# A decoder trunk on eight cores: halo and sample rows ride as a fifth row of prompt passes 1 and 3, sample states in pass 2

## The chip, the cores and the metric

One Trainium2 chip, all 8 cores, each with its own 16 of the 128 sample sequences and its own eighth of the prompt; the cores exchange nothing. The metric is the device time in microseconds (us) of the slowest core, median over runs.

## The reference, cut to what matters

One decoder layer. A combined projection feeds softmax attention over a window of 128 (plus 16 meta tokens and a sink) and a gated linear recurrence with a 128x128 state for each of 8 heads; both are gated, merged, projected, normalised, and go through a feed-forward part with a causal convolution of width 3. It is computed for a prompt of 16384 tokens and for a sample group of 128 sequences with 8 new tokens each, which bring their own caches and their own recurrent states.

```python
def trunk_layer(x, attn_fn, hgrn_fn, conv_buf, lb, w_in_l, norm_g_l, w_out_l, ...):
    qa, ka, va, hq, hf, hi, hg, ga, gb = split_columns(x @ w_in_l)
    o_attn, attn_state = attn_fn(qa, ka, va)
    q, k, v, log_f = hgrn_gates(hq, hf, hi, lb)
    o_hg, hg_state = hgrn_fn(q, k, v, log_f)
    o_hg = rms_norm(o_hg, norm_g_l) * jax.nn.silu(hg)
    merged = jax.nn.sigmoid(ga) * o_attn + jax.nn.sigmoid(gb) * o_hg
    x = layer_norm(DEEPNORM_ALPHA * x + merged @ w_out_l, ln1_g_l, ln1_b_l)
    ffn_out, conv_state = conv_ffn(x, conv_buf, w_up_l, conv_w_l, conv_b_l, w_down_l)
    x = layer_norm(DEEPNORM_ALPHA * x + ffn_out, ln2_g_l, ln2_b_l)
def hgrn_sample(q, k, v, log_f, s0):          # S = exp(lf) S + k v ; o = q S
def conv_ffn(x, conv_buf, ...):               # u, val = x @ w_up ; gelu(conv(u)) * val @ w_down
```

## The kernel before, in words

A core handles 2048 prompt tokens in four passes of 512 (stages 1 to 4, four rows of 128 tokens each). Ahead of them stands stage 0 with 640 columns: 512 tokens ahead of the core's share, of which the last 128 are the halo (row 3: the window's keys, and the convolution's last two tokens), and the core's 128 sample tokens (row 4). What each engine does and in what order is written out by hand: `step_order` (L67) makes one list of (stage, step) pairs, and all five engine programs (`pe_program`, `act_program`, `dve_program`, `pool_program` L1431, `sp_program` L1536) walk that list in order, so an engine that waits holds back everything that stands behind it on that engine.

**Weights.** 34 units of 128x8x512 (1,024 KB in bf16): F 4, KV 1, Q 2, HI 2, HG 2, GB 2, GA 2, O 2, UP 11, DN 6. Three slots `wbuf` hold them; at unit i the load of unit i+2 is issued. A unit in `CAST` is loaded from the f32 array `W` by POOL's queue, which converts it (L1440), and SP stores the bf16 form into `Wb` (L1581); later uses are plain loads from `Wb` by SP (L1554). A unit in `CONVERTED` (the 11 UP units) goes from DRAM to DRAM (L1484), one at a time, at steps in stages 0 and 1, each waiting for the one before. So stage 0 casts 17 units, stage 1 loads those 17 and the 11 UP units plainly and casts the 6 DN units.

**Stage 0.** `begin(0)`: F, KV, Q for 640 columns. `mixers(0)`: HI for five rows, then GA, HG, GB for rows 3 and 4, with the halo's attention, the sample's attention (`satt`, 4 steps), the recurrence's update over the four 128-token blocks, then 16 steps `sb`: for each q, one of the core's 16 sequences, the state (8 heads, 128x8x128 f32, 512 KB) is loaded (L1571; four buffers), copied to bf16 by ACT (L1062), multiplied by PE (8 products of 8 columns, L726, and 8 of 128 columns, L734), updated by DVE in 8 instructions (L1308) and stored (L1624). `first_merge`: output projection and LN1 of rows 3 and 4, woven with the F units of stage 1; then their x1 is put into DRAM (`x1Tk`, `x1k`) and brought back in pass 1's merge.

**A pass.** `begin` (KV, F, Q and the decay chains `lna`, `lnb`, mostly woven into the pass before), `mixers` (HI, then GA, GA, HG, GB, HG, GB, each 4 row blocks of 8 matmuls of 512 columns; beside them the steps of attention and recurrence; `mrg` L1326 to L1332 merges a row on DVE), `merge` (output projection `wo`, L1338, LN1, L1145 to L1161, transposes), `up` (11 units, 44 chunks of 8 matmuls), `down` (6 units, 4 rows, woven with the next pass's F units). In pass 1's `up` each chunk comes twice: 512 columns for the prompt, 128 or 130 for stage 0 (128 sample columns, and with "u" the two halo columns); in pass 1's `down` each unit has a fifth row, the sample.

**POOL's queue** issues the casts, the x loads (`load_x`: stage 1 at stage 0's unit O0) and the caches (at Q0, L1446 to L1449) and computes small things between. **SP's queue** issues stores, plain loads, tokens for the residual, states. LN parameters (2.6 MB, L1608, L1610) go out at stage 0's step kd.

Of the kernel before, what the change touches and what calls it, by code (L numbers as in the profile page):

```python
# [66 lines left out]
def step_order():  # L67

# [8 lines left out]
    def rows(st):  # L77
        return [0, 1, 2, 3] if st else [3, 4]

    def f_unit(st, i):  # L80
        put(st, ("unit", U_F + i))
        for h in (2 * i, 2 * i + 1):
            put(st, ("hf", h), ("hq", h))
# [14 lines left out]
    def weave(st, a, b):  # L98

        for n in range(max(len(a), len(b))):  # L100
            if n < len(a):
                put(st, *a[n])
            if n < len(b):
                put(st, *b[n])

    def begin(st):

        if st == 0:
            f_unit(st, 0)
            f_unit(st, 1)  # L110
# [4 lines left out]
        f_unit(st, 2)  # L115
        f_unit(st, 3)
# [4 lines left out]
    def mixers(st):  # L121
        dense = []
        for half in range(2):
            dense += [[("unit", U_HI + half)] * (n == 0) + [("hi", half, j)] for n, j in enumerate(range(4 if st else 5))]
        for kind, u, half in (("ga", U_GA, 0), ("ga", U_GA, 1), ("hg", U_HG, 0), ("gb", U_GB, 0), ("hg", U_HG, 1), ("gb", U_GB, 1)):
            dense += [[("unit", u + half)] * (n == 0) + [(kind, half, j)] for n, j in enumerate(rows(st))]
        items = [(j, k) for j in (range(4) if st else (3,)) for k in range(4)]
# [3 lines left out]
        if st:  # L131
            heads = [s for m in range(4) for s in ([("hga", m)], [("hgo", m), ("hgu", m)])]
            rest = back[8:] + [[("av",) + items[-1]]]
            back = back[:8] + [s for pair in zip(heads, rest) for s in pair] + rest[len(heads):]
            for n in range(4):
                back[n].append(("ket", 4 + n))
        else:
            back += [[("av",) + items[-1], ("hgu", 0)]] + [[("satt", n)] for n in range(4)]
            back = [[("ket", h)] for h in range(4, 8)] + [[] for _ in range(4)] + back + [[("hgu", 1)], [("hgu", 2)], [("str",), ("hga", 3)]]
            back += [[] for _ in range(len(dense) - len(back))] + [[("hgo", 3), ("hgu", 3), ("hga", 4)]]  # L140
            back += [[("sb", b)] for b in range(16)] + [[("hgo", 4)]]
        if st == 2:
            put(0, ("ln2s", 4), ("ln2m", 4), ("ln2", 4))
        back.insert(0, [])
        for n in range(max(len(dense), len(back))):
            if st > 1 and n % 4 and n < 16:
                put(st - 1, (("ln2s", "ln2m", "ln2")[n % 4 - 1], n // 4))
            if n < len(dense):
                put(st, *dense[n])
            if n < len(back):  # L150
                put(st, *back[n])
            if st and n in (29, 31):
                put(st, ("mrg", (n - 29) // 2))

    def merge(st, nxt):

        if not nxt:
# [17 lines left out]
        put(st, ("unit", U_O + 1), ("wo", 0, 1), ("ln1", 0))
        put(nxt, kv[2])
        put(st, ("wo", 1, 1), ("xb", 0), ("ln1", 1))
        put(nxt, kv[3])
        put(st, ("wo", 2, 1))
        put(nxt, *u0, q0[0])  # L180
        put(st, ("xtr", 0), ("xb", 1), ("ln1", 2), ("wo", 3, 1), ("xb", 2), ("ln1", 3))
        put(nxt, q0[1])
        put(st, ("xtr", 1))
        put(nxt, *q0[2:])
        put(st, ("xtr", 2), ("xb", 3))
        put(nxt, *u1, *q1[0:3])
        put(st, ("xtr", 3))
        put(nxt, q1[3])

    def first_merge():  # L190

        put(0, ("unit", U_O), ("mrg", 3), ("mtr", 3), ("mrg", 4), ("wo", 3, 0), ("mtr", 4), ("wo", 4, 0))
        put(0, ("unit", U_O + 1), ("wo", 3, 1), ("ln1", 3), ("wo", 4, 1), ("ln1", 4))
        f_unit(1, 0)
        put(0, ("xb", 3), ("xtr", 3))
        f_unit(1, 1)
        put(0, ("xb", 4), ("xtr", 4))

    def up(st):
        both = (0, 1) if st == 1 else (st,)  # L200
        for ci, (kind, m) in enumerate(UP_CHUNKS):
            if ci % 4 == 0:
                put(st, ("unit", U_UP + ci // 4))
            for s in both:
                put(s, (kind, m))
            for s in both:
                if kind == "u" and m:
                    put(s, ("gelu", m - 1))
                if kind == "u" and m == NFF - 1:
                    put(s, ("gelu", m))  # L210

    def down(st, nxt):
        def dn(g):
            put(st, ("unit", U_DN + g), *[("dn", g // 3, g % 3, j) for j in rows(st)])

        def dn_first(g):
            if st == 1:
# [9 lines left out]
        f_unit(nxt, 0)  # L227
        f_unit(nxt, 1)
        a, b = ln_steps(0), ln_steps(4)
        for g in (0, 1, 2):  # L230
            put(st, ("unit", U_DN + g))
            dn_first(g)
            for n, j in enumerate(rows(st)):
                put(st, ("dn", 0, g, j))
# [6 lines left out]
        for g in (3, 4, 5):  # L241
            put(st, ("unit", U_DN + g))
            dn_first(g)
            for n, j in enumerate(rows(st)):
                put(st, ("dn", 1, g - 3, j))
# [4 lines left out]
    mixers(0)  # L250
    first_merge()
# [18 lines left out]
CAST = {(0, u) for u in range(U_UP)} | {(1, u) for u in range(U_DN, NU_W)}  # L270
CONVERTED = list(range(U_UP, U_DN))
CONVERT = dict(zip([(st, s) for st, s in ORDER if s[0] == "unit" and (
# [1506 lines left out]
```

## Time and profile before

| | |
|---|---|
| median of 3 runs (range) | 1576.14 us (1575.55 to 1607.95) |
| the profiled execution's own time | 1577.29 us |
| its span, slowest core (core 4) | 1576.3 us |
| the other cores | 1549.7 to 1575.3 us |
| PE busy, mean granted clock on core 4 | 1296.3 us (82%), 0.916 |

The span is what the rows add up to; the profiled execution's own time is 1.0 us longer than it. A time in a row is counted from the span's start. Granted clock 1.00 is TensorE's upper level (2.4 GHz), 0.50 the lower (1.2 GHz). "DMA share" is the mean busy share of the core's 16 DMA engines.

### The profile page before, as it was taken

Reading aid. Unit: us, or ns where it says so; the run is one execution under the profiler, and the core shown is the slowest. Engines: PE = TensorE matmul, PEld = TensorE weight load, DVE = VectorE, ACT = ScalarE, POOL = GpSimd, SP = SyncE. Lnnn points to the kernel's source line nnn. Section 1 sums busy time; section 2 is a strip of 40 time slices with the busy share of each in tenths; the row PEclk is TensorE's granted clock in tenths of the full one; section 3 lists DMA queues with packets and bytes.
Section 4 is the critical chain, followed back from the end, with each engine's and each line's share of the span. In section 5 each row is a group of like instructions: output and inputs, shape, how many; then the busy total and the mean of one; then the engine's idle time right before and its main releaser. Section 6 shows DMA issues by size and latency. Waiting matters only on the chain.

```text
span 1576.3 us, 27154 instructions; the slowest of 8 cores (1549.7 to 1576.3 us)
## 1 busy us (share of the span) xinstructions
PE 1296.3 (82%) x8540; PEld 645.4 (41%) x8540; DVE 966.2 (61%) x1942; ACT 735.9 (47%) x1322; POOL 183.3 (12%) x250
## 2 busy tenths in 40 slices
PE   3565763566887899999998999989889999886996
PEld 2342432322343455544444444444444444442442
DVE  1441356534645868667678576767766577776755
ACT  2453232234664366543763554467355445734530
POOL 1130010102103000023030001212100021210001
PEclk9787675677998999999999999999999999997998
DMA  9999949977994533497524334495334444332442
GB/s 164 230 206 208 201 103 283 196 198 148 157 174 109 190 110 135 115 220 199 171 97 168 136 149 161 151 209 166 135 142 161 148 150 156 110 127 82 153 161 107
DMA packets 63996, 251.72 MB, mean 160 GB/s; under 512 B 8066, under 2 KB 29698, under 8 KB 40914
## 3 DMA queue, kind: packets, MB, share of 16 engines
q1 hardware_dynamic: 51762, 206.12, 38.9%
q0 software_dynamic: 12096, 43.88, 19.5%
q8 instruction: 73, 1.20, 0.3%
q14 instruction: 65, 0.53, 0.1%
HBM read 249.92 MB, written 59.40 MB: 196 GB/s over the span
## 4 chain that ended last, share of the span: by engine, by line
PE 54%; DVE 15%; DMA 14%; issue 9%; ACT 5%; POOL 1%; DVEq 1%; ACTq 0%; SPq 0%; POOLq 0%
PE pb L554 30%; PE pb L561 11%; PE pb L880 7%; DMA sb_wbuf<-W 6%; DMA Wb<-W 3%; DMA sb_wbuf<-Wb 2%; DVE sb_stat L1145 2%; DVE sb_S L1277 1%; DVE sp_x L1328 1%; DMA Wb<-sb_wbuf 1%; DVE sp_gt L1203 1%; ACT sb_tg L990 1%; PE pb L571 1%; DVE sp_rg L1326 1%; DVE sb_xe L1241 1%
## 5 line engine op out<-in xcount | busy, mean ns | idle before, releaser
L554 PE MATMUL pb<-sp_ke,sb_wbuf 128*128 128x512 bf16 x1408 | 314.1, 381 | 1.5 <-ACT sp_ke L1090 1.5
L554 PEld LDWEIGHTS pb<-sp_ke,sb_wbuf 128*128 128x128 bf16 x1408 | 136.5, 98 | 159.1 <-issue 5.1
L561 PE MATMUL pb<-sb_wbuf,sb_xTb 128*128 128x512 bf16 (+1 forms) x576 | 133.1, 380 | 12.7 <-ACT sb_v_st L970 12.7
L561 PE MATMUL pb<-sb_wbuf,sp_xTb 128*128 128x512 bf16 (+1 forms) x576 | 130.2, 373 | 0.0
L990 ACT ACTIVATE sb_tg<-pb 128x512 f32<-128x512 f32 x108 | 64.3, 595 | 134.9 <-PE pb L561 105.8
L554 PE MATMUL pb<-sb_xTb,sb_wbuf 128*128 128x512 bf16 x416 | 103.7, 409 | 18.4 <-DMA sb_xTb<-xT 5.4
L1107 ACT ACTIVATE sp_rg<-pb 128x512 f32<-128x512 f32 x88 | 52.6, 598 | 126.0 <-PE pb L554 121.0
L1241 DVE TENSOR_TENSOR sb_xe<-sb_xe,sb_masks 128x512 bf16<-128x512 bf16 x136 | 69.0, 525 | 60.5 <-ACT sb_xe L1019 58.1
L880 PE MATMUL pb<-sb_wbuf,sb_xe 128*128 128x512 bf16 x448 | 99.0, 379 | 1.5 <-DMA sb_wbuf<-Wb 1.5
L554 PE MATMUL pb<-sp_xTb,sb_wbuf 128*128 128x512 bf16 x416 | 94.3, 379 | 6.7 <-ACT sp_ke L1090 2.8
L561 PE MATMUL pb<-sb_wbuf,ss_xTw 128*128 128x512 bf16 (+1 forms) x200 | 58.0, 450 | 38.3 <-DMA sb_wbuf<-W 27.0
L1377 DVE SCALAR_TENSOR_TENSOR sp_rg<-sp_rg,sb_cw 128x512 f32<-128x512 f32 (+1 forms) x110 | 73.9, 672 | 20.9 <-ACT sp_rg L1110 18.5
L561 PEld LDWEIGHTS pb<-sb_wbuf,sb_xTb 128*128 128x128 bf16 x576 | 53.9, 100 | 68.4 <-issue 17.9
L1379 DVE SCALAR_TENSOR_TENSOR sp_rg<-sp_rg,sb_cw 128x512 f32<-128x512 f32 (+1 forms) x110 | 73.8, 671 | 12.2 <-DVE sp_rg L1377 0.9
L561 PE MATMUL pb<-sb_wbuf,sp_kb 128*128 128x512 bf16 x256 | 63.2, 395 | 14.7 <-ACT sp_kb L1070 9.4
L561 PEld LDWEIGHTS pb<-sb_wbuf,sp_xTb 128*128 128x128 bf16 x576 | 52.9, 98 | 54.2 <-issue 1.7
L1492 POOL CAST sp_bufA<-sp_gt 128x512 bf16<-128x512 f32 x32 | 26.8, 837 | 401.8 <-DVE sp_gt L1193 401.8
L1019 ACT ACTIVATE sb_xe<-pb 128x512 bf16<-128x512 f32 x136 | 73.4, 597 | 0.0
L554 PEld LDWEIGHTS pb<-sb_xTb,sb_wbuf 128*128 128x128 bf16 x416 | 42.2, 104 | 74.4 <-issue 34.9
L554 PE MATMUL pb<-ss_xTw,sb_wbuf 128*128 128x256 bf16 (+1 forms) x272 | 43.2, 327 | 35.7 <-DMA sb_wbuf<-W 31.6
L1110 ACT ACTIVATE sp_rg<-pb,sb_cb,sb_cw 128x512 f32<-128x512 f32 x88 | 68.0, 773 | 0.0
L880 PEld LDWEIGHTS pb<-sb_wbuf,sb_xe 128*128 128x128 bf16 x448 | 43.8, 98 | 54.6 <-issue 2.0
(264 smaller groups left out, 2195.8 us busy)
## 6 DMA issues: line engine op xcount, KB each, us to landing
sb_wbuf<-Wb SPq DMA_DIRECT2D x130, 1024.0 KB, 5.4
sb_wbuf<-W POOLq DMA_DIRECT2D x23, 1024.0 KB, 15.0
Wb<-sb_wbuf SPq DMA_DIRECT2D x23, 1024.0 KB, 11.7
Wb<-W POOLq DMA_DIRECT2D x11, 1024.0 KB, 13.0
sb_xe<-xtok SPq DMA_DIRECT2D x34, 256.0 KB, 5.2
y<-sp_x SPq DMA_DIRECT2D x16, 512.0 KB, 3.0
ss_s0f<-s SPq DMA_DIRECT2D x8, 512.0 KB, 5.7
ss_kTc<-s SPq DMA_DIRECT2D x8, 512.0 KB, 5.1
```

Source lines behind the costliest of these rows:

```text
L554: ins = pe.matmul(pb[b][:, 0:n], lhsT=w[:, k, c4 * 128:(c4 + 1) * 128], rhs=rhs(k), start=(k == 0), stop=(k == 7))
L561: ins = pe.matmul(pb[b][0:m, a:512], lhsT=lhs(k), rhs=w[:, k, a:512], start=(k == 0), stop=(k == 7))
L880: ins = pe.matmul(pb[b][:, :], lhsT=t["hT"][m][:, jr:jr + 128], rhs=w[U_DN + 3 * chh + kg][:, kq, :], start=(m == 0), stop=(m == NFF - 1))
L990: act.activation(out=tg[n % 2][:], in_=pb[bank(kind, st, half, j)][:, :], func=AF.Tanh, scale=0.5).then_inc(*G["tg"].up(st, kind, half, j))
L1019: act.activation(out=eT[n % 3][:, h2, :], in_=pb[bank("sc", st, j, k, h2)][:, :], func=AF.Exp).then_inc(*G["eT"].up(st, j, k, h2))
L1107: act.activation(out=t["uc"][m % 2][:, 2:514], in_=pb[b][:, :], func=AF.Copy).then_inc(*G["uc"].up(st, m))
L1110: act.activation(out=t["ct"][m % 2][:], in_=pb[b][:, :], func=AF.Identity, scale=cw[:, m, 2:3], bias=cb[:, m:m + 1]).then_inc(*G["ct"].up( ...
L1145: dve.bn_stats(out=stat6[n][:, hh, :], in_=src[:, hh * 512:(hh + 1) * 512]).then_inc(*G["ln_bn"].up(which, st, j, hh))
L1241: ins = dve.tensor_tensor(out=e, in0=e, in1=masks[:, mi:mi + 2, :].unsqueeze(2).broadcast_to([128, 2, 2, 128]), op=ALU.mult)
L1377: dve.scalar_tensor_tensor(out=co, in0=u1, scalar=cw[:, m, 1:2], in1=co, op0=ALU.mult, op1=ALU.add).then_inc(*G["conv1"].up(st, m))
L1379: dve.scalar_tensor_tensor(out=co, in0=u0, scalar=cw[:, m, 0:1], in1=co, op0=ALU.mult, op1=ALU.add).then_inc(*G["conv"].up(st, m))
L1492: pool.tensor_copy(out=t["qq"][:, h, :, :].rearrange("p m (a t) -> p m a t", t=64)[:, :, 0:3:2, :], in_=qv).then_inc(*G["q_d"].up(st, h))
```

## The change

Of stage 0 there remain the projections F, KV, Q and HI, the attention of both rows and the recurrence's updates and outputs. What follows for its two rows is done later: the halo row's gates, output projection and LN1 as a first, fifth row of pass 1, the sample row's as that of pass 3, with `up` and `down` of the sample in pass 3 too. In pass 1's `up` the two halo columns get a chunk of their own (`uh`, 8 matmuls of 2 columns, 22 times). What the late rows need (x, om, o, and for the states q, ke, v, A) is put into DRAM by SP (`keepx`, `keep`) and brought back (`bringx`, `bring`, `sbk`). The 16 state blocks are spread over pass 2, four slots for each: 8 slots in the end of its mixers, 8 in its merge, 44 in its up, the rest at once behind it; there are two state buffers instead of four, one bf16 copy instead of two, and a store has to be done before the buffer is loaded anew. Stage 0 casts 9 units; pass 1 casts the other 25 (GA, HG, GB, O, UP, DN) on loading; nothing is converted from DRAM to DRAM. The caches and x of stage 1 are loaded at Q1, in that order, and the LN parameters at pass 1's KV unit. Pass 1's first two F units are the filler of the sample's attention.

```diff
+HOST = {3: 1, 4: 3}
+EXTRA = {1: 3, 3: 4}
+SSTATE = 2
...
+    def state_slots():
+        out = []
+        for q in range(16):
+            out.append([("sbl", q + 1)] * (0 < q < 15) + [("sbp", q)])
+            out.append([("sb", q)])
+            out.append([("sbu", q)])
+            out.append([])
+        return out
...
+    def first_mixers():
+        dense = []
+        for half in range(2):
+            dense += [[(0, ("unit", U_HI + half))] * (n == 0) + [(0, ("hi", half, j))] for n, j in enumerate(range(5))]
+        dense += f_unit(1, 0) + f_unit(1, 1)
+        items = [(3, k) for k in range(4)]
+        back = [[("ket", h)] for h in range(4, 8)] + [[("keepx",)]]
...
+        back += [[("av",) + items[-1], ("hgu", 0)], [("satt", 0)], [("hgu", 1), ("satt", 1)], [("hgu", 2), ("satt", 2)], [("hga", 3), ("satt", 3)],
+                 [("hgo", 3), ("hgu", 3)], [("str",), ("hga", 4)], [("keep",)]]
...
+        rows = ([(0, ex)] if ex else []) + [(st, j) for j in range(4)]
         for kind, u, half in (("ga", U_GA, 0), ("ga", U_GA, 1), ("hg", U_HG, 0), ("gb", U_GB, 0), ("hg", U_HG, 1), ("gb", U_GB, 1)):
-            dense += [[("unit", u + half)] * (n == 0) + [(kind, half, j)] for n, j in enumerate(rows(st))]
+            dense += [[(st, ("unit", u + half))] * (n == 0) + [(s, (kind, half, j))] for n, (s, j) in enumerate(rows)]
...
+            if n == base and ex:
+                put(0, ("mrg", ex))
+            if n in (base + 1, base + 3):
+                put(st, ("mrg", (n - base) // 2))
...
     def up(st):
-        both = (0, 1) if st == 1 else (st,)
+        other = {1: "halo", HOST[4]: "sample"}.get(st)
         for ci, (kind, m) in enumerate(UP_CHUNKS):
             if ci % 4 == 0:
                 put(st, ("unit", U_UP + ci // 4))
+            if other == "halo" and kind == "u":
+                put(0, ("uh", m))
+            both = (0, st) if other == "sample" else (st,)
...
+            state_slot(st, 1)
+        if st == SSTATE:
+            while slots:
+                state_slot(st, 1)
+            put(0, ("hgo", 4))
...
-            if st == 1:
+            if st == HOST[4]:
                 put(0, ("dn", g // 3, g % 3, 4))
...
-CAST = {(0, u) for u in range(U_UP)} | {(1, u) for u in range(U_DN, NU_W)}
-CONVERTED = list(range(U_UP, U_DN))
...
+CONVERTED = []
+CAST = {(0, u) for u in range(U_HG)} | {(1, u) for u in range(U_HG, NU_W) if u not in CONVERTED}
...
+            s0f = [bufA[:, 4096 + 2048 * i:6144 + 2048 * i].bitcast(F32).rearrange("p (h d) -> p h d", d=128) for i in range(2)]
+            s0b, kem, qs4, ke4, hv4, oiT = [bufA[:, 8192 + 1024 * i:9216 + 1024 * i].rearrange("p (h d) -> p h d", d=128) for i in range(6)]
...
+            def sample_state(q, ring, first):
+                b = fill(first, ("inter", q), G["oiT"], q)
+                pe.wait_ge(*G["s0b"].at(q))
...
+                elif kind == "sbp":
+                    act.wait_ge(*G[f"s0f{q % 2}"].at(q))
+                    if q > 0:
+                        act.wait_ge(*G["mm_inter"].at(q - 1))
+                    act.activation(out=s0b, in_=s0f[q % 2], func=AF.Copy).then_inc(*G["s0b"].up(q))
+                elif kind == "sbu":
+                    act.wait_ge(*G["mm_inter"].at(q))
+                    act.activation(out=oiT[:, :, q * 8:q * 8 + 8], in_=pb[bank("inter", q)][:, 0:64]..., func=AF.Copy)
...
-                    if st == 0 and s[1] == U_O:
-                        pool.wait_ge(*G["tr_s"].at())
+                    if st == 0 and s[1] == U_Q + 1:
+                        load_cache(0)
+                        load_cache(1)
                         load_x(1)
...
             def load_state(q):
-                if q > 3:
-                    sp.wait_ge(*G[f"hs{q % 4}"].at(q - 4))
-                sp.dma_start(out=s0f[q % 4][:], in_=s0_d[:, q, :, :]).then_inc(*G[f"s0f{q % 4}"].dma(q))
+                if q > 1:
+                    sp.wait_ge(*G[f"hs{q % 2}"].at(q - 2))
+                sp.dma_start(out=s0f[q % 2], in_=s0_d[:, q, :, :]).then_inc(*G[f"s0f{q % 2}"].dma(q))
...
+                elif kind == "sbk":
+                    sp.wait_ge(*G["mm_hgO"].at(SSTATE, 3, 1))
+                    sp.wait_ge(*G["keep"].at("ats"))
+                    load_state(0)
+                    for i, tile in enumerate((qs4, ke4, hv4)):
+                        sp.dma_start(out=tile.rearrange("p h d -> p (h d)"), in_=ks_d[i]).then_inc(*G["sbk"].dma(i))
+                    sp.dma_start(out=ATs[0][:].rearrange("p a q -> p (a q)"), in_=ks_d[3]).then_inc(*G["sbk"].dma("ats"))
+                    load_state(1)
+                elif kind == "sbl":
+                    load_state(s[1])
+                elif kind == "sbu":
+                    q = s[1]
+                    sp.wait_ge(*G["s_state"].at(q, 7))
+                    sp.dma_start(out=hs_d[q].rearrange("h k v -> k h v"), in_=s0f[q % 2]).then_inc(*G[f"hs{q % 2}"].dma(q))
```

## Rows read from the trace of the kernel before

**Rows 1.** The page: span, busy time, and the DMA share in 40 slices.

```profile
span 1576.3 us, 27154 instructions; the slowest of 8 cores (1549.7 to 1576.3 us)
...
PE 1296.3 (82%) x8540; PEld 645.4 (41%) x8540; DVE 966.2 (61%) x1942; ACT 735.9 (47%) x1322; POOL 183.3 (12%) x250
...
DMA  9999949977994533497524334495334444332442
```

**Rows 2.** Stretches: us, busy (count) of PE, PEld, DVE, ACT, POOL, clock, DMA, GB/s.

```profile
4.50:133.00 128.50, 64.28 (x432) 40.91 (x432) 43.88 (x99) 46.34 (x89) 23.67 (x46) 0.83 1.03 204
...
228.30:285.40 57.10, 20.54 (x256) 16.56 (x257) 39.11 (x139) 16.93 (x18) 0.00 (x0) 0.51 0.88 254
...
562.00:659.00 97.00, 96.93 (x710) 54.85 (x711) 76.13 (x218) 60.43 (x156) 0.00 (x0) 1.00 0.34 124
659.00:735.50 76.50, 76.50 (x368) 35.10 (x367) 47.59 (x82) 29.05 (x48) 17.96 (x21) 1.00 0.92 218
...
879.50:955.60 76.10, 76.06 (x353) 34.54 (x354) 50.97 (x106) 40.18 (x67) 0.00 (x0) 1.00 0.41 151
```

**Rows 3.** The chain that ended last, in order of time: start us, us, what.

```profile
94.90 37.99 DMA sb_wbuf<-W
...
562.07 111.47 PE pb L554 x776
...
879.54 91.67 PE pb L554 x424
...
1166.30 91.67 PE pb L554 x424
...
1446.09 78.63 PE pb L554 x352
```

**Rows 4.** PE in order of time, up to pass 1's gates.

```profile
163.13 3.57 PE L561 MATMUL pb<-sb_wbuf,ss_xTw 128*128 128x512 bf16 x8 [5.61 <-DMA sb_wbuf<-W]
...
209.26 3.31 PE L561 MATMUL pb<-sb_wbuf,ss_xTw 128*128 128x512 bf16 x8
...
228.66 0.34 PE L726 MATMUL pb<-ss_bufA,ss_gt 128*128 128x8 bf16 x8 [2.32 <-ACT ss_gt L1062]
...
346.88 3.61 PE L554 MATMUL pb<-sb_xTb,sb_wbuf 128*128 128x512 bf16 x16 [1.48 <-ACT ss_ke L1090]
...
401.99 3.62 PE L561 MATMUL pb<-sb_wbuf,sb_xTb 128*128 128x512 bf16 x16
...
479.83 0.27 PE L641 MATMUL pb<-sp_hv,sb_ATs 128*128 128x128 bf16 x1 [12.12 <-ACT sb_eM L1010]
```

**Rows 5.** DMA queues over the span, and issues with median us to landing.

```profile
q1 hardware_dynamic: 51762, 206.12, 38.9%
q0 software_dynamic: 12096, 43.88, 19.5%
...
y<-sp_x SPq DMA_DIRECT2D x16, 512.0 KB, 3.0
ss_s0f<-s SPq DMA_DIRECT2D x8, 512.0 KB, 5.7
...
hs<-ss_s0f SPq DMA_DIRECT2D x8, 512.0 KB, 4.5
```

**Rows 6.** DVE in order of time: pass 2's merge, first and last instruction of the chain.

```profile
829.85 1.22 DVE L1326 TENSOR_TENSOR sp_rg<-sp_rg,sp_gt 128x1024 f32<-128x1024 bf16 x1
...
872.59 1.28 DVE L1161 SCALAR_TENSOR_TENSOR sp_x<-sp_x,sb_rs,sb_lnp 128x1024 f32<-128x1024 f32 x1 [0.17 <-DVE sp_x L1152]
```

**Rows 7.** PE in order of time: the first matmul behind up, passes 1 and 2.

```profile
659.56 4.70 PE L554 MATMUL pb<-sp_xTb,sb_wbuf 128*128 128x512 bf16 x21
...
957.24 9.01 PE L554 MATMUL pb<-sb_xTb,sb_wbuf 128*128 128x512 bf16 x41
```

**Rows 8.** DVE: masking ke for a state; eight 128x128 updates of the prompt's state.

```profile
L1301 DVE TENSOR_SCALAR ss_kb<-ss_ke,ss_rowmask x16: 478/481/484, 228.0 to 283.3; 128x1024 bf16<-128x1024 bf16 x16
...
814.34 2.15 DVE L1277 SCALAR_TENSOR_TENSOR sb_S<-sb_S,sb_dec,pb 128x128 f32<-128x128 f32 x8
```

More of the change, by code:

```diff
@@ L104, in weave, with state_slot @@
                 put(st, *b[n])
+    def state_slots():
[6 more added lines that the diff above has]
+        return out
+    slots = state_slots()
+    def state_slot(st, late=0):
+        if st == SSTATE and slots:
+            put(0, *[s + (late,) if s[0] == "sb" else s for s in slots.pop(0)])
     def begin(st):
         if st == 0:
-            f_unit(st, 0)
-            f_unit(st, 1)
+            put_f(st, 0)
+            put_f(st, 1)
         ku, kd, vu, kv = keys(st)
@@ L190, in first_merge @@
[L190 to L197, printed above, removed]
+        at(0, "mtr")
+        for n, (s, j) in enumerate(rows):
+            if n < 3:
+                put(nxt, (kd[1], kv[0], kv[1])[n])
+            if n < 2:
+                put(st, ("mrg", n + 2))
+            put(s, ("wo", j, 0))
+            at(n + 1, "mtr")
+            state_slot(st)
@@ new lines, in merge @@
+        put(st, ("unit", U_O + 1))
+        fill = [[kv[2]], [kv[3]], [*u0, q0[0]], [q0[1]], [q0[2]]]
+        for n, (s, j) in enumerate(rows):
+            put(s, ("wo", j, 1))
+            if n == 2:
+                put(nxt, *fill[n])
+            at(n - 2, "xtr")
+            at(n - 1, "xb")
+            at(n, "ln1")
+            if n != 2:
+                put(nxt, *fill[n])
+        last = len(rows) - 1
+        tail = [*q0[2:]] if not ex else [q0[3]]
+        at(last - 1, "xtr")
+        put(nxt, *tail)
@@ L199, in up @@
+        at(last, "xb")
+        put(nxt, *u1)
+        for n, q in enumerate(q1):
+            if n == 3:
+                at(last, "xtr")
+            put(nxt, q)
+            state_slot(st)
     def up(st):
-        both = (0, 1) if st == 1 else (st,)
+        other = {1: "halo", HOST[4]: "sample"}.get(st)
         for ci, (kind, m) in enumerate(UP_CHUNKS):
@@ L232, in down @@
             dn_first(g)
-            for n, j in enumerate(rows(st)):
-                put(st, ("dn", 0, g, j))
+            for n in range(4):
+                put(st, ("dn", 0, g, n))
                 if n % 2 and a:
@@ L243, in down @@
             dn_first(g)
-            for n, j in enumerate(rows(st)):
-                put(st, ("dn", 1, g - 3, j))
+            for n in range(4):
+                put(st, ("dn", 1, g - 3, n))
                 if n % 2 and b:
@@ L249, in step_order @@
     begin(0)
-    mixers(0)
-    first_merge()
+    first_mixers()
     begin(1)
@@ L1024, in mix @@
                     if m == 4:
[L1025 to L1029 removed]
+                        act.wait_ge(*G["hs0"].at(14))
+                    elif st == 0:
+                        act.wait_ge(*G["keepx"].at(4))
+                    x1 = E["x1"] if m == 4 else t["x1"][:, row(st, m), :]
                     n = XTN[st, m]
@@ L1220, in gate @@
                 else:
-                    g = t["G"][:, row(st, j), half * 512:(half + 1) * 512]
+                    g = late("G", st, j)[:, half * 512:(half + 1) * 512]
                     dve.wait_ge(*G["gate_p"].at(st, "hg", half, j))
@@ L1468, in step @@
                         if st == 1:
-                            for q in range(12, 16):
-                                pool.wait_ge(*G[f"hs{q % 4}"].at(q))
+                            pool.wait_ge(*G["keep"].at("ats"))
                         else:
@@ L1499, in step @@
                     n = GATE[(st,) + s]
-                    if half == 0 and j == rows(st)[0]:
+                    if half == 0 and st and j == 0:
                         pool.wait_ge(*G["c_lnp"].at(3))
```

524 lines of the change are left out of this document (273 added, 251 removed).

## The prediction, made before the changed kernel ran

> **What bounds the kernel now.** I read the page first. PE is busy 82% of the span, and the DMA line shows where it isn't: of the first twelve slices (473 us) nine stand at 9 tenths or more, of the other 28 one; most of these stand at 3 to 5 [rows 1]. So the kernel has two halves with different limits. The stretches confirm it: from 4.5 to 133 us the DMA engines are full (1.03) and PE works half the time, at a clock of 0.83; in the states' stretch (228 to 285) the share is 0.88, PE is busy 20.5 of 57.1 us and its clock 0.51; in pass 2's up (879.5 to 955.6) PE has no idle time at clock 1.00 and DMA stands at 0.41 [rows 2]. The chain of waits says the same of instructions: one cast load takes 38 us from issue to landing in the front, and each pass has a long piece of pure PE work, its up, at 562.07, 879.54, 1166.30 and 1446.09 [rows 3]. I use these four as milestones: 562.1, then spacings of 317.5, 286.8 and 279.8, then 130.2 to the end. Pass 1 (317.5) is 30.7 longer than pass 2, as it carries the sample's up and down.
>
> **Front: up to pass 1's HI, 402.0 before [rows 4].** The change takes eight cast units out of stage 0 (GA, HG, GB, O), their 32 row blocks and the state stretch. What is left is limited by DMA until x of pass 1 lands, as PE needs it for the first F unit, and the sample's attention stands behind that. The price of a byte: the software queue moved 43.88 MB in 19.5% of 1576.3 us, 7.0 us for each MB written; the hardware queue 206.12 MB in 38.9%, 2.98 us [rows 5]. A unit (1.05 MB) so costs 7.3 us cast and 3.1 us plain. As a test: what landed by 132.9 (HI's second unit, [rows 3]) is 8 or 9 casts, x, caches, masks (13.5 MB: 95 us) and 12.3 MB of stores, LN parameters, states and small things (37 us), 136 with the start at 4.5; 133 was measured. After: casts and x of stage 0, caches and x of pass 1, 14.6 MB (102 us), and 10.7 MB plain (32 us), as LN parameters and states are gone: 136 to 138. Some loads wait for slots that PE frees, so I take 141. Then four steps of sample attention, each with one dense block of 8 matmuls: 163.13 to 209.26, 46 us, as before (the block is an F block now, at the same half clock). Behind them stood five gate blocks until the first state at 228.66, 19.4 us; there are four F blocks now: 17. Then KV to HI of pass 1, 346.88 to 401.99: 55 us, a chain of ACT and DVE that the change leaves as it is. 141+46+17+55 = **259**. The keep and keepx stores (2.8 MB, 8 us of DMA) lie beside PE work with a DMA share far from full; without that cover they would cost their 8 us.
>
> **Pass 1, HI to up, 160.1 before.** In it PE waited 12.1 us at once [rows 4], while POOL, in order, sat in the DRAM-to-DRAM conversions ahead of the small operation that ACT needed. These are gone, and with the half clock behind them I take off 14. What is late next there is nothing but PE's own work. The halo row adds five gate blocks ahead of the last unit (8 matmuls at 0.216: 1.73 each, 8.7 us) and its share of the merge, where DVE is the chain: 829.85 to 873.87 for four rows, 11.0 us each [rows 6], of which I take 10.2 as one wait in it (0.7) is shared: **19** in all (16 if PE's blocks hide a part, 24 if the DVE chain starts a row late). The eight casts here have 5 blocks or 15 us a unit, against 10.5 us of DMA. 160+19-14 = 165: up of pass 1 begins at **424** instead of 562.
>
> **Pass 1's up to pass 2's up, 317.5 before.** The sample's chunks go: up took 97.5 us in pass 1 (562.07 to 659.56) and 77.7 in pass 2 (879.54 to 957.24), so -19.8 [rows 3, 7]; the sample's down, 44 matmuls at 0.216, -9.5. The 176 two-column matmuls of uh cost PE 5 to 10 us (eight with 8 columns took 0.34, [rows 4]), but PE will wait here anyway, so nothing: units now arrive by cast. PE needs 7.06 us for a unit of up, and cast plus store cost 10.5 by the queues' prices. The nearest stretch is pass 1's down (659 to 735.5, DMA 0.92 [rows 2]): 70.4 us of share for six casts, six stores and five plain loads (15.7), so 9.1 each. I take **9.5**. Two units are there or under way as up begins; the fourth is the first one late, by 3, then seven more by 2.4 each: 20, and 4 in down, where the casts follow without a break: +24. Ends: -2 (PE's pace holds) and +45 (12 to 13 a unit, if a store must land before the load in its slot).
>
> By the Trainium skill's page "HBM Reference", section "Specifications (TRN2)", each of two cores that stream together gets about 358 GB/s; a cast unit with its store reads 2.1 MB and writes 1.05 MB of HBM, so an estimate from that page is 8.8 us a unit. The stall would then be 15 and not 24 us, and the total 9 us lower; the trace's 9.1 to 10.5 stands above it.
>
> States 0 to 3 fall into pass 2's mixers and merge. A state costs DVE 0.48 for the mask and 2.15 for eight updates [rows 8], and PE about 0.9. Two states stand in the DVE chain (5.3), one behind LN1 where PE waits for DVE's last row (2), the first waits for its load, issued only one step ahead (3), and PE adds some 2: +12 (5 to 25). The sample's LN2 moves from pass 2's start to pass 4's and costs there what it saves. 317.5-19.8-9.5+24+12 = **324**.
>
> **Pass 2's up to pass 3's up, 286.8 before.** Eleven states in eleven units. PE: 7.06+0.9 = 8.0. DVE: 51.0 us in 11 units [rows 2], 4.6 each, plus 2.6 is 7.3, and some 0.8 between dependent instructions, 8.1. And there is a loop: with two buffers, state q+2 can be loaded only once q is stored. From the bf16 copy of q: half a unit to its products' turn, 0.9 for the products, 2.2 for the updates, 1.1 (an estimate) for what DVE has ahead of them, a store (3.0 to 4.5), a load (3 to 5.7 [rows 5]), in two units: 1.5 T = 10.2 to 14.4, T = 6.8 to 9.6. I take T = **9.0**, near the upper end, since ACT, DVE and SP each take these waits in order, and conversion of ct or the next weight load queues behind them. 11x1.94 = 21; the 16th state and the output of row 4, behind up with no dense work to cover them, 4 (2 to 8). The sample as fifth row in pass 3: 19. 286.8+21+4+19 = **331**.
>
> **Pass 3's up to pass 4's, 279.8 before**: the sample's up 19.8 and down 9.5: **309**. In pass 3 the units are plain loads and 9 us per unit, so nothing is late. **Pass 4's up to the end**: 130.2.
>
> **The sum.** 424+324+331+309+130 = 1518 of span, against 1576.3: -58. The profiled execution had 1.0 us outside its span, and the median lies 1.15 below that execution, so **1518 us**. Where it comes from: front -143, pass 1's stall -14, less two rows at 19, casts 24, states 37; the up and down of the sample only move.
>
> **The rivals.**
> *The states hold pass 2 up (slower).* Place: ACT's copy (sbp) waits in order for a state's load. If the two buffers don't overlap in fact, a state takes copy, products, updates, store and load in a row and then the next slot, 15 to 17 us instead of 9. For it: four buffers were needed before, and even so a state took 3.6 us in a stretch that DMA filled. Against it: the same legs there were 4.5 and 5.7 us under full DMA, and here DMA has half its time free. Price at 16: 11x7 + 4x7 = 105, 1623. It decides from 14.6 us a state on (16 states, +90 to pass 1607.7). Chance 0.04.
> *The casts hold pass 1's up.* 12.5 us a unit: +30, and down +8: 1556. For it: a cast took 38 us in the front [rows 3]. Against it: the down stretch, six casts with PE at 76.50 of 76.50 us [rows 2]. Chance 0.12.
> By the Trainium skill's page "SBUF — State Buffer", section "SBUF: two separate sides", GpSimd can't write the descriptors of its DMAs while VectorE runs certain two-port operations, so casts under a busy VectorE would start late. By that rule this rival would be likelier; the trace has six casts under VectorE at 47.6 of 76.5 us with no wait of PE.
> *The front shrinks less.* Pass 1's x lands later, or its begin waits on keep, on reloaded F units or on POOL: HI at 290 instead of 259, 1549. Chance 0.10.
> *Both covers hold.* Units arrive at PE's pace and the states hide under it at T = 7.9: 24+8+12 less, 1474. Chance 0.12.
>
> **How the numbers follow.** Forecast 0.62, own range 1492 to 1542. A measurement tells about 2% from no change: 1544.6 and 1607.7 are the bounds. Faster by more: the forecast nearly whole (0.59), both covers 0.12, a third of the other two rivals on the fast side (0.05): 0.76. Slower: 0.04. Within: 0.20. Range 1472 to 1565.
>
> **What would show it.** Right: HI of pass 1 at 250 to 270, the state stretch gone from the front and DMA share falling from 140 us on; up of pass 1 at 415 to 435; in it PE waiting for casts, 95 to 103 us long, DMA share over 0.9; up of pass 2 at 9 us a unit, waits for ACT's copy or the mask; up of pass 3 of 97 us. Wrong: no DMA waits in pass 1's up; a pass 2 up over 130 us; PE waiting after 141 us for anything but the attention's own chain.

## The result, and the profile after

The changed kernel took 1558.7 us (median of 4 runs, 1556.7 to 1561.5), the kernel before 1578.4 (median of 4): a ratio of 0.988, 95% interval 0.985 to 0.991. Ratios and intervals are taken from fast runs alone; the kernel before has one slow run, 1608.0, beside three of 1575.6 to 1580.7. The changed kernel is faster by 1.2%. Forecast was 1518 us and 3.7%, so the sign was right, the gain less than half of the forecast one, and the time outside the forecast's own range (1492 to 1542), though inside the wide one (1472 to 1565); by the 2% named above it counts as no change. 40 us are missing. The page of the profile after (span, PE's row, the DMA share in 40 slices, the queues):

```profile
span 1558.4 us, 27461 instructions; the slowest of 8 cores (1532.1 to 1558.4 us)
...
PE 1275.2 (82%) x8564; PEld 643.8 (41%) x8716; DVE 964.5 (62%) x1942; ACT 735.3 (47%) x1334; POOL 185.4 (12%) x250
...
DMA  9897142949499999446476549334333433332442
...
q1 hardware_dynamic: 54706, 201.92, 38.6%
q0 software_dynamic: 13152, 43.88, 18.4%
```

Against [rows 1] the full stretch of the front now ends with the fourth slice, and a valley stands behind it (1, 4, 2); the casts that left the front come back as single slices of 9 at 273 and 351 us and as five in a row at 429 to 623 us. One digit fits nothing in the forecast: the 9 of slice 25, at 935 to 974 us, in pass 3, where no weight is cast.

PE in order of time gives the milestones: x of pass 1, HI of pass 1, up of pass 1, up of pass 2:

```profile
137.36 3.57 PE L623 MATMUL pb<-sb_xTb,sb_wbuf 128*128 128x512 bf16 x8 [11.83 <-DMA sb_xTb<-xT]
...
259.34 2.97 PE L630 MATMUL pb<-sb_wbuf,sb_xTb 128*128 128x512 bf16 x12
...
434.20 0.34 PE L623 MATMUL pb<-sp_bufA,sb_wbuf 128*128 128x2 bf16 x8 [0.84 <-ACT sp_bufA L1048]
...
767.29 3.61 PE L623 MATMUL pb<-sp_ke,sb_wbuf 128*128 128x512 bf16 x16 [0.84 <-ACT sp_bufA L1048]
```

The front came out as forecast: x at 137 (141), HI at 259 (259); the stretch between the two is 4 us longer than forecast (122, 118), so two small misses cancel. Up of pass 1 starts at 434 and not at 424. The largest single wait of the kernel, apart from the front's, is this one, in pass 3:

```profile
977.38 1.01 PE L630 MATMUL pb<-sb_wbuf,sp_kb 128*128 128x512 bf16 x2 [18.53 <-DMA sp_kb<-kx]
```

That is the sample row's first gate block, which waits for x of the sample (kx, 256 KB). The sync engine's queue shows what was issued ahead of that load:

```profile
935.88 0.70 SPq L1684 DMA_DIRECT2D wks<-cwk_raw  x1
936.62 1.48 SPq L1685 DMA_DIRECT2D wvs<-cwv_raw  x1
946.77 0.35 SPq L1764 DMA_DIRECT2D y<-sp_x  x1
947.20 0.49 SPq L1636 DMA_DIRECT2D sb_wbuf<-Wb  x1
949.96 0.32 SPq L1712 DMA_DIRECT2D sp_kb<-kx  x1
```

and the issues of 930 to 985 us (KB each, median us to landing):

```profile
wks<-cwk_raw SPq DMA_DIRECT2D x1, 1920.0 KB, 22.1
wvs<-cwv_raw SPq DMA_DIRECT2D x1, 1920.0 KB, 31.4
sp_xTb<-xT POOLq DMA_DIRECT2D x1, 1024.0 KB, 44.0
...
sp_kb<-kx SPq DMA_DIRECT2D x1, 256.0 KB, 27.2
```

The two copies of the window caches to the output (3.8 MB, DRAM to DRAM) were issued at this place in the kernel before as well, with no load behind them for which a fifth row waited. The stretches show what they do (columns as in [rows 2]):

```profile
434.20:533.50 99.30, 84.16 (x519) 38.98 (x530) 54.28 (x110) 44.31 (x89) 5.00 (x10) 0.97 1.01 234
767.30:868.80 101.50, 89.12 (x550) 45.50 (x562) 83.29 (x218) 54.26 (x93) 0.00 (x0) 0.97 0.67 229
935.30:958.00 22.70, 21.58 (x189) 10.41 (x190) 19.02 (x42) 14.13 (x29) 4.55 (x8) 1.00 1.01 180
958.00:978.00 20.00, 1.04 (x7) 0.55 (x8) 2.04 (x5) 1.00 (x3) 0.00 (x0) 0.58 0.88 209
```

DMA is full while PE still works, then PE stands for 19 us of 20 and its clock falls to 0.58. The first two stretches are up of pass 1 (99.3 us, forecast 97.7) and of pass 2 (101.5, forecast 102.7 with its tail).

**All cores, not one.** The forecast used the trace of the slowest core. The cores run the same program, but differ by up to 27 us, and in this kernel's kx wait from 9.6 to 18.8 us. For what follows I took three marks in each pass on each of the eight cores: H, PE's first HI matmul; C, DVE's first copy into the convolution's halo (3 to 4.5 us behind up's first matmul); D, PE's first matmul of down. The means over the cores:

```
stretch     before  after   change  forecast's change
to H1        399.9  260.4   -139.5  -143
H1 to C1     158.5  174.6    +16.1    +5   (-14 +19)
C1 to D1     106.1  111.0     +4.9     0.2 (-19.8 +20)
D1 to H2      62.2   58.7     -3.5    -5.5 (-9.5 +4)
H2 to C2     148.9  159.5    +10.6   +12
C2 to D2      86.8  112.2    +25.4   +25   (21 +4)
D2 to H3      52.7   52.7      0       0
H3 to C3     145.5  181.6    +36.1   +19
C3 to D3      86.8  106.0    +19.2   +19.8
D3 to H4      52.7   62.2     +9.5    +9.5
H4 to C4     139.8  142.9     +3.1     0
C4 to end    125.6  125.5     -0.1     0
sum         1565.5 1547.3    -18.2   -58
```

So 17 of the missing 40 us lie in pass 3's H3 to C3, 11 in pass 1's H1 to C1, 5 in C1 to D1, 3 in pass 4's mixers, 3.5 in the front, 2 in D1 to H2, and the rest takes off 2.

### The profile page after: what moved, and what is told of

It is laid out like the page before. It is cut to its first block, busy times and chain, and to the rows that moved or that the text cites. A ratio compares the mean times of both kernels' runs of the same rounds, so it can differ in the third digit from the quotient of the medians.

```text
span 1558.4 us, 27461 instructions; the slowest of 8 cores (1532.1 to 1558.4 us)
## 1 busy us (share of the span) xinstructions
PE 1275.2 (82%) x8564; PEld 643.8 (41%) x8716; DVE 964.5 (62%) x1942; ACT 735.3 (47%) x1334; POOL 185.4 (12%) x250
## 4 chain that ended last, share of the span: by engine, by line
PE 50%; DMA 19%; DVE 15%; issue 9%; ACT 5%; POOL 1%; DVEq 1%; ACTq 0%; SPq 0%; POOLq 0%
PE pb L623 23%; PE pb L630 13%; PE pb L948 6%; DMA sb_wbuf<-W 6%; DMA sb_xTb<-xT 3%; DMA Wb<-sb_wbuf 3%; DMA sp_kb<-kx 3%; DMA ss_xmT<-xmT 2%; DVE sb_stat L1225 2%; DMA sp_bufA<-s 1%; PE pb L640 1%; DVE sb_xe L1324 1%; DVE sp_x L1413 1%; DVE sb_S L1362 1%; DMA hs<-sp_bufA 1%
## 5 line engine op out<-in xcount | busy, mean ns | idle before, releaser
L623 PE MATMUL pb<-sp_ke,sb_wbuf 128*128 128x512 bf16 x1366 | 320.9, 384 | 18.0 <-DMA sb_wbuf<-W 13.2
L630 PE MATMUL pb<-sb_wbuf,sb_xTb 128*128 128x512 bf16 (+1 forms) x552 | 125.3, 372 | 14.8 <-ACT sb_v_st L1043 12.7
L630 PE MATMUL pb<-sb_wbuf,sp_kb 128*128 128x512 bf16 x339 | 89.7, 411 | 43.6 <-DMA sp_kb<-kx 23.7
L1462 DVE SCALAR_TENSOR_TENSOR sp_rg<-sp_rg,sb_cw 128x512 f32<-128x512 f32 (+1 forms) x110 | 73.8, 671 | 18.5 <-ACT sp_rg L1190 15.5
L630 PEld LDWEIGHTS pb<-sb_wbuf,sp_kb 128*128 128x128 bf16 x352 | 34.7, 104 | 85.7 <-issue 56.3
```

The costliest lines, as they stand in the source:

```text
L623: ins = pe.matmul(pb[b][:, 0:n], lhsT=w[:, k, c4 * 128:(c4 + 1) * 128], rhs=rhs(k), start=(k == 0), stop=(k == 7))
L630: ins = pe.matmul(pb[b][0:m, a:512], lhsT=lhs(k), rhs=w[:, k, a:512], start=(k == 0), stop=(k == 7))
L1462: dve.scalar_tensor_tensor(out=co, in0=u1, scalar=cw[:, m, 1:2], in1=co, op0=ALU.mult, op1=ALU.add).then_inc(*G["conv1"].up(st, m))
```

## The experiments

Each run is compared with the changed kernel by these stretches, which differ by 1 to 3 us between runs of equal code, and by its ratio to the kernel before (0.988 for the changed kernel; 0.001 is 1.6 us). The kernel before was measured anew beside each group of experiments and took 1576 to 1581 us, so ratios, and not medians, are compared. The ratios' intervals reach 3 to 10 us to either side.

**1. The copies elsewhere.**

```diff
-                    if st == 3 and u == U_HI:
+                    if st == 4 and u == U_HI:
```

> Edit: the two window-cache copies (2 x 1920 KB, DRAM to DRAM) are issued at pass 4's first HI unit instead of pass 3's. Theory (queue): in pass 3 the 256 KB load kx for the sample row stands behind 3.8 MB of copies; without them it lands in 5 to 13 us instead of 27, PE's wait of 18.5 us at 977 falls to 0 to 5, pass 3's HI to up falls from 183.1 to 162 to 168, and the whole is 15 to 21 us shorter, about 1540. Pass 4 has no kx, its mixers (DMA share under 0.5) hide the copies: its HI to up stays within 2 us. Rival (load is slow anyway): y stores (1 MB), x of pass 4 by cast and four plain units fill the same stretch; then the wait stays at 12 us or more and the gain is under 7 us. Rival (only postponed): pass 4 grows by 8 us or more.

Measured: ratio 0.981 (0.978 to 0.983), 1552.0 us. H3 to C3 fell from 181.6 to 166.7, on every core (166.4 to 166.9, where it had been 176.6 to 186.5). Issues of this kernel at 940 to 975 us:

```profile
sp_xTb<-xT POOLq DMA_DIRECT2D x1, 1024.0 KB, 11.0
sp_kb<-kx SPq DMA_DIRECT2D x1, 256.0 KB, 5.3
```

kx lands in 5.3 us instead of 27.2, with the same y stores and the same cast of x beside it, and PE waits for it nowhere in pass 3. So the copies are the cause, and the rival that the load is slow anyway falls. That it is the place in the sync engine's queue, as the theory says, is not shown: x of the next pass is issued by GpSimd, on another queue, 3 us behind the copies, and took 44.0 us with them and 11.0 without. The core's 16 DMA engines, whose share counts both queues, were full too (1.01, then 0.88); no run put the copies on a queue of their own. The gain is smaller than 15 us, 0.7% or 11 us by the ratios (7 by the medians and by the means of the profiled cores). Pass 4 gives 3 of it back: H4 to C4 is 145.6 in the mean and 149.5 on two cores, short of the second rival's 8. The chain of waits there:

```profile
1287.16 32.27 DMA sb_wbuf<-Wb
```

A plain weight load behind the copies takes 32 us, of which PE waits for 2.5 on this core. What is issued next behind 3.8 MB lands late there too; only what that is changes with the place.

**2. The copies in ten pieces.**

```diff
-                    if st == 3 and u == U_HI:
-                        sp.dma_start(out=wks_d[:, :], in_=cwk_raw_d[:, 8 * 256:128 * 256]).then_inc(*G["o_end"].dma("old", "k"))
-                        sp.dma_start(out=wvs_d[:, :], in_=cwv_raw_d[:, 8 * 256:128 * 256]).then_inc(*G["o_end"].dma("old", "v"))
+                    if st == 3 and U_UP <= u < U_UP + 10:
+                        out, raw = ((wks_d, cwk_raw_d), (wvs_d, cwv_raw_d))[(u - U_UP) % 2]
+                        c = (u - U_UP) // 2 * 24 * 256
+                        sp.dma_start(out=out[:, c:c + 24 * 256], in_=raw[:, 8 * 256 + c:32 * 256 + c]).then_inc(*G["o_end"].dma("old", u))
```

> Edit: the two window-cache copies are cut into ten pieces of 384 KB, one issued behind each plain unit load of pass 3's up, where DMA stands at 0.35. Theory (length of what stands ahead in the queue decides): pass 3's HI to up is 163 to 166 as with the copies in pass 4, no unit of up comes late (pass 3's up stays at 106 from its first convolution to down's first matmul), and pass 4's HI to up is back at 141 to 144, where it was 149.6 with the whole copies in it: 17 to 21 us less than the changed kernel, 1538 to 1542. Rival (the copies cost DMA time wherever they stand): pass 3's up grows by 5 us or more, and the gain stays at 11 us as with the copies in pass 4.

Measured: 0.981 (0.978 to 0.985), 1551.8 us. By stretch it did what the theory said: H3 to C3 166.7, C3 to D3 106.0 on every core as before, H4 to C4 back at 143.0. Issues at 1098 to 1207 us:

```profile
sb_wbuf<-Wb SPq DMA_DIRECT2D x13, 1024.0 KB, 4.8
wks<-cwk_raw SPq DMA_DIRECT2D x5, 384.0 KB, 5.5
wvs<-cwv_raw SPq DMA_DIRECT2D x5, 384.0 KB, 5.6
```

A piece takes 5.5 us and the unit loads between them 4.8. The total did not follow: it is no better than in experiment 1, where 1538 to 1542 had been expected, and the gain stays at the rival's 11 us, though not for the rival's reason. In the profiled run two cores of one die ran pass 4's up and the rest with a clock of 0.79 to 0.86 (C4 to D4 82 and 83 us, 73 on the others), and one of these set the time; whether that happened in the other runs is not known. H1, C1 to D1 and C2 to D2 were each about 2 us longer in the mean than in the changed kernel, in stretches that the edit doesn't touch. The stretch shows the 15 us; the time shows 11 of them. The edit changes both the size of the copies and their place; which of the two counts no run separates.

**3. Fewer casts in pass 1's up.**

```diff
-CONVERTED = []
+CONVERTED = [U_UP + 1, U_UP + 3, U_UP + 5, U_UP + 7, U_UP + 9, U_UP + 10]
...
-                            pool.wait_ge(*G["wc"].at(u - 2))
+                            pool.wait_ge(*G["wc"].at(CONVERTED[CONVERTED.index(u) - 1]))
```

> Edit: six of the eleven up units (the 2nd, 4th, 6th, 8th, 10th and 11th) are converted DRAM to DRAM at six unit slots of pass 1's begin and HI, where DMA stands at 0.2 to 0.45, so that pass 1's up loads them plain and stores only five. Theory (bytes): pass 1's up is limited by DMA throughput, 9.6 us for a unit that is cast and stored; with six of them plain (about 3.1 us each) DMA needs 5 x 9.6 + 6 x 3.1 = 67 us, less than PE's 78 to 82, so up falls from 108.5 to 80 to 88, the whole by 18 to 28 us. Rival (the loop of a slot): a cast unit's load, store and the next load in the same slot follow one another, 28 us for three units, whatever DMA carries; then the units still come late by the legs and up falls by under 12 us. Rival (given back ahead): the conversions delay x, caches or the ordered work of GpSimd in pass 1's begin, as 12.1 us at once did in the kernel before; up of pass 1 then starts 8 us or more after 425.

Measured: 0.980 (0.978 to 0.983), 1550.9 us. C1 to D1 fell from 111.0 to 92.5 on all eight cores: PE's own pace, though not the 80 to 88 of the theory. Of PE's waits in pass 1's up (us in total, times, longest) this is left of 13.2 us for casts:

```profile
PE pb L623 <- DVE sb_xe L1469: 1.4, 1, 1.4
PE pb L623 <- ACT sp_bufA L1048: 0.8, 1, 0.8
```

So the casts cost 18.5 us in up. The 5.7 between 92.5 and the 86.8 of a pass without the halo's two-column matmuls, which stay, is put down to these; no run leaves them out. H1 to C1 grew from 174.6 to 182.1, and this rival came true: GpSimd waited for its own conversions,

```profile
POOL Wb L1565 <- DMA Wb<-W: 38.3, 4, 13.5
```

and the DMA share at 268 to 330 us was 0.93 (0.72 in the changed kernel). With the 2 us by which H1 is later, half of the gain was given back ahead.

**4. Both.** 

> Both edits together: the copies at pass 4's HI and six up units converted in pass 1's begin. They are in different passes, so the theory is that they add: 33 to 49 us less than the changed kernel, 1510 to 1526, which is where the forecast stood. Rival: one gives back what the other gains (a clock or contention effect), then the sum is under 25 us.

Measured: 0.973 (0.971 to 0.974), 1537.5 us. They add: 1.2% for the change, 0.7 for the first, 0.8 for the second, 2.7 for all. In microseconds it is 25 off the changed kernel by the ratios and 21 by the medians, so not 33 to 49 and at or under the rival's bound of 25. But the stretches are those of the single runs (H3 to C3 166.3, C1 to D1 92.5, H1 to C1 183.9): each alone gave less than I expected, and neither took from the other.

**5. The order of the same bytes.** CONVERTED is the first six units of up.

> Edit: as convert6 (same slots), but it is the first six units of up that are converted, so its last five are cast one behind another and run into down's six casts. The bytes are the same; only the order differs. Theory (a cast and its store take 9.6 us and the three slots hold no more than two units of head start, so PE's surplus of the plain units can't be stored up): the five cast units are late by 2 us each less the head start, up is 97 to 103 from its first convolution to down's first matmul instead of 92.5, and down is longer by 0 to 4. Rival (only the total of bytes in up counts): 92.5 stays.

Measured (one run, 1557.7 us): C1 to D1 is 98.4 to 101.9, mean 99.7; D1 to H2 is 58.5, as in experiment 3. So the order counts, and not the bytes alone: six plain units ahead did not cover the five casts behind them, which came 7 us late in all, and with the casts between plain units all of it is hidden. That three buffers hold no stock is the likely reason; no run had more.

**6. The conversions earlier.** The slots are F 0, F 1, KV, F 2, F 3 and Q; the units as in experiment 3.

> Edit: as convert6, with the six conversions at the slots of F 0, F 1, KV, F 2, F 3 and Q (from about 145 us on) instead of KV, F 2, F 3, Q, Q+1 and HI (210 to 320 us). In convert6 up of pass 1 was 18 us shorter, but HI to up 9 us longer (median of the cores 173.5 to 183), with GpSimd waiting 46 us for its own conversions. Theory (given back since conversions share the queue with the casts of pass 1's mixers): HI to up is back at 171 to 177, up stays at 92.5, the whole is another 7 to 10 us below convert6, about 1541. Rival (a conversion of 3 MB beside x's load delays the front): x's first matmul or HI comes 5 us or more later (medians of the cores 140 to 144 and 262 to 264 so far).

Measured: 0.978 (0.974 to 0.983), 1549.4 us. H1 to C1 is back at 173.7, as the theory says. But the mean H1 went from 260.4 in the changed kernel to 266.8 (262.5 in experiment 3), as the rival says: 6 us given back in another place, and a total near 1549 instead of 1541. In both places tried, pass 1's begin or its mixers paid 6 to 8 us for these six conversions.

**7. The states out of pass 2's up.** The kernel computes and stores states 0 to 3 alone; the other twelve and their part of the sample's output are left out.

```diff
-        for q in range(16):
+        for q in range(4):
...
```

> Edit: only states 0 to 3 are computed and stored (the output of the other twelve is left out), so pass 2's mixers and merge are as they are and its up has no states. Theory: the eleven states in pass 2's up cost what the forecast took, 101.5 falls to 77 to 79, 22 to 25 us, and the whole by as much. Rival (up has another cause beside the states, such as plain loads or the sample's tail): it stays above 85. Mixers and merge of pass 2, 158.3, stay within 2 us.

Measured (one run, 1539.9 us, 0.974 of the kernel before): C2 to D2 is 87.8 instead of 112.2, H2 to C2 160.4 instead of 159.5. The expectation counts up from its first matmul to its last, 101.5 before; in that measure it is now 76.6, under the theory's 77 to 79 and far from the rival's 85. The states cost 24.4 us in up. The chain of pass 2's up in the changed kernel runs through an update, a store and a load:

```profile
777.45 2.16 DVE sp_bufA L1394 x8
...
779.68 3.31 DMA hs<-sp_bufA
...
783.05 4.34 DMA sp_bufA<-s
...
802.94 2.16 DVE sp_bufA L1394 x8
```

From 777.45 by 802.94 and 828.24 to 853.55 it is 25.4 us each time, with three states in it: 8.5 us a state where the forecast took 9.0. PE's own waits in that up are short ones, most of them for DVE's mask:

```profile
PE pb L801 <- DVE sp_bufA L1385: 8.3, 11, 0.9
PE pb L794 <- ACT sp_bufA L1136: 3.3, 2, 2.6
```

The run shows what the states cost. Whether the two buffers or the order of the five engines' steps sets the 8.5 is not shown, as no run had more buffers.

**8. The fifth row's place.** In GA 0 of passes 1 and 3 the extra row comes last.

```diff
-            dense += [[(st, ("unit", u + half))] * (n == 0) + [(s, (kind, half, j))] for n, (s, j) in enumerate(rows)]
+            order = rows[1:] + rows[:1] if ex and (u, half) == (U_GA, 0) else rows
+            dense += [[(st, ("unit", u + half))] * (n == 0) + [(s, (kind, half, j))] for n, (s, j) in enumerate(order)]
...
-                    used(st, u, G["mm_gate"], st, kind, half, j)
+                    used(st or HOST[j], u, G["mm_gate"], st, kind, half, j)
```

> Edit: in the first gate unit (GA 0) of passes 1 and 3 the fifth row's block comes after the four prompt rows instead of ahead of them; nothing else moves. Theory (the kx load is late for its own reason, and PE only has to be given other work meanwhile): the wait for kx in pass 1 (5.1 us) goes, the one in pass 3 falls from 9 to 19 us (by core) by the four blocks of 1.7 us, 7 us, to 3 to 12; HI to up is 3 to 5 us shorter in pass 1 (mean of the cores 174.6) and 6 to 8 in pass 3 (181.6). Rival (another wait of the same size stands behind it, in ACT's exponentials or the row's later steps): pass 1 stays within 2 us of 174.6.

Measured (one run, 1541.7 us, where the kernel before took 1576.2 and not 1581: a ratio of 0.978): H3 to C3 is 171.0, 10.6 less and more than the theory's 6 to 8. The wait for kx in pass 3 is gone on six cores, 2.7 us on core 2, and this on core 0, where it is longest:

```profile
976.90 3.02 PE L631 MATMUL pb<-sb_wbuf,sp_kb 128*128 128x512 bf16 x8 [2.93 <-DMA sp_kb<-kx]
```

In pass 1 H1 to C1 is 172.4, 2.2 us less and not the 3 to 5: the rival's bound was 2. No other wait is needed to explain it. The 5.1 us were those of core 6; in the changed kernel the wait for kx in pass 1 was 4.1, 3.5, 4.9 and 5.1 us on four cores, and the other four show none, a mean of 2.2.

**9. Together.** First pieces and early conversions, then with five conversions (F 1, KV, F 2, F 3, Q) and the row's new place, then with six and that place.

> Both: the copies in ten pieces in pass 3's up, six units converted early in pass 1. Theory (they add, as copies and conversions did): 1520 to 1526, 0.962 to 0.966 of the kernel before. Rival: one of them gives back; 1530 or more.

> Edits: copies in ten pieces in pass 3's up; five units of up converted at the slots of F 1, KV, F 2, F 3 and Q; the fifth row last in GA 0. Theory: the front gives back 2 to 4 us instead of the 6 of six early conversions (HI at 263 to 265), HI to up of pass 1 is 169 to 172, up stays within 2 us of 92.5, pass 3's HI to up is 164 to 167: the mean of the cores is 1512 to 1518, the time 1521 to 1527, ratio 0.962 to 0.966. Rival (five cast units more in a row hold up, or the row's place gives nothing): 1530 or more.

> Edits: as pieces_convert6_early with the fifth row last in GA 0. Theory: 3 to 5 us below it (1532), from pass 1's wait for kx alone, as pass 3 has none any more: 1527 to 1529; HI of pass 1 stays at 266 to 268. Rival: the row's place gives nothing, 1532.

Measured: 0.968 (0.964 to 0.972), 1532.3 us; 0.968 (0.963 to 0.973), 1529.5 us; 0.973 (0.967 to 0.979), 1539.4 us. The three can't be told apart by time. The first reaches its rival's bound of 1530, but its stretches are those of the single runs (H1 267.1, H1 to C1 176.2, C1 to D1 92.5, H3 to C3 166.8), and by the ratios the two edits add. By stretch the second is what was expected: H1 264.0, H1 to C1 172.4, C1 to D1 92.5, H3 to C3 166.4. The rival of the second, 1530 or more, is missed by half a microsecond only; the mean of its cores, 1516 over the four runs that its ratio uses, is within the 1512 to 1518 that was forecast. With copies in pieces the row's place in pass 3 gives nothing (166.4 beside 166.7), as nothing is waited for there. The third took 1539 instead of 1527 to 1529: in its profile two cores of one die ran pass 4's up at 0.83 (first row, from the first convolution on) and set the time:

```profile
1394.00:1482.00 88.00, 88.00 (x344) 36.83 (x343) 53.11 (x110) 40.32 (x67) 0.00 (x0) 0.83 0.34 120
1482.00:1530.00 48.00, 46.20 (x176) 18.76 (x174) 18.17 (x24) 0.00 (x0) 5.27 (x6) 0.81 0.30 110
```

All three beat both kernels: about 3% below the kernel before, 1.5 to 2% below the changed one.

## Why the prediction was half right

**Right.** The front: -139.5 of -143, worked out from the DMA prices of [rows 5]. Pass 2: states in mixers and merge +10.6 of +12, in up +25.4 of +25. Experiment 7 shows the states as the cause in up; the forecast's loop of two buffers is in the chain, but no run tests it. The casts' pace: 9.5 us a unit was taken and one slot's loop shows it. The chain in pass 1's up:

```profile
426.55 11.63 DMA sb_wbuf<-W
438.24 13.00 DMA Wb<-sb_wbuf
451.77 14.49 DMA sb_wbuf<-W
466.33 16.02 DMA Wb<-sb_wbuf
482.88 12.70 DMA sb_wbuf<-W
495.64 11.43 DMA Wb<-sb_wbuf
507.60 16.96 DMA sb_wbuf<-W
```

From 438.24 to 466.33 to 495.64 it is 28.1 and 29.3 us for three units, 9.4 to 9.8 each, with DMA at 1.01 in that stretch. In this chain a store does land before the next load in its slot. The forecast had tied 12 to 13 us a unit to that, and it did not come, as three slots run side by side. The price of this was 18.5 us in up (forecast 20). In down some 6 came (4): D1 to H2 is 58.7, and 52.7 in pass 2, where nothing is cast.

The estimate from the Trainium skill's page "HBM Reference", section "Specifications (TRN2)", was 8.8 us a unit. The trace stands above it, at 9.4 to 9.8, so the measured row decides.

The rule of the Trainium skill's page "SBUF — State Buffer", section "SBUF: two separate sides", that GpSimd can't write descriptors while VectorE runs certain operations, would have made late issues here. VectorE was busy 54.3 of these 99.3 us, and up of pass 1 was not longer than DMA's full share explains; whether single issues were held no run here shows.

**Wrong, the main step: "The sample as fifth row in pass 3: 19".** The forecast priced the row's matmuls and its share of the merge, with the price of pass 1. It asked for pass 3 only whether weights would be late ("the units are plain loads and 9 us per unit, so nothing is late"), and in pass 3's up nothing was. It never listed the row's own load, and so not what is issued just ahead of it: the two copies have no row in the argument. The term measured 36.1 and not 19. The row without that wait costs 21 (145.5 to 166.7, experiment 1); the load behind the copies costs 15 in the mean and 20 on the core that set the time. PE's own wait for it is 9.6 to 18.8 us, 13 in the mean, and the clock is low behind it (0.58 up to 978 us). Experiments 1 and 2 remove it and experiment 8 most of it, in three ways.

**Wrong: pass 1's -14 and +19.** The 12.1 us stall that goes away [rows 4] belongs to the core that was profiled. In the same trace of the kernel before it was 0.6, 8.9, 5.5, 0, 12.1, 6.3, 6.1 and 0 us on cores 0 to 7, a mean of 4.9, so about 5 could go and not 12 to 14. What stood against it was the row's 21, if it costs in pass 1 what experiment 1 shows for pass 3, and a kx wait of 2.2 in the mean. That sum is 18 for a measured +16.1. Experiment 8 took the 2.2 away; for the split of the rest no run was made.

**Wrong: the two-column matmuls at nothing.** "PE will wait here anyway" hides them only while it waits. 92.5 with casts out of the way against 86.8 without the halo makes 5.7 us, at the low end of the 5 to 10 that were priced and then dropped.

**Not settled.** Pass 4's mixers grew by 3.1 us. The sample's LN2 moved there and was taken to cost what it saves in pass 2; that is the likely term, but no run moved it alone.

The rivals: "the casts hold pass 1's up", at 12.5 us a unit and 1556 us, gave nearly the measured time for a wrong reason; the pace was 9.6. A right total is no proof of a mechanism. The states' rival did not come (8.5 us a state, not 15 to 17), nor did a shorter gain in the front (HI at 259, not 290) or the cover of both (the casts cost 18.5 us, the states 24.4).

The forecast counts one full DMA slice behind the front of the kernel before; its row shows two. Nothing in the sum hangs on that.

## What to carry to other kernels

When a change adds a load, write down what is issued just ahead of it, on its own queue and on the others, and how many bytes that is. A large copy that nothing waits for may cost next to nothing until something with a reader is put behind it. Here the copies cost 15 us ahead of the fifth row's load, 3 in pass 4's mixers, and nothing in pass 3's up in ten pieces behind loads that have slack. And read the stretch that a term comes from on all cores before it goes into a sum: the slowest core's stall is often its own (12.1 us there, 4.9 in the mean; 5.1 us and 2.2 for the load in pass 1).

## What the hardware showed that was not expected

A 256 KB load took 5.3 us to land, 13.2 beside casts, and 27.2 behind 3.8 MB of copies. A 1 MB load took 4.8 us between pieces of 384 KB and 32.3 behind the whole copies, and one issued by another engine 3 us behind them 44.0 instead of 11.0. Six DRAM-to-DRAM conversions took 11 to 27 us each to land, in a stretch where DMA stood at 0.40 and then 0.72 without them, and lengthened pass 1's begin or mixers by 6 to 8 us in both places tried. In pass 4's up PE has no idle time. There two cores of a die showed a clock of 0.8 to 0.9 in three profiled runs, and from the first convolution to down that stretch was 78 to 87 us instead of 73, while all eight cores of the changed kernel ran it at 1.00. All three kernels have the copies in pieces, but so has a fourth whose profile doesn't show it; what sets this off no run here tells.
